# Merge stage of a two-block transformer step: modulation weighed into two buffers, sums as rows

## The edit

The weighing of a unit goes to one of two buffers (`adas[0]`, `adas[1]`; the second lies in a free part of the weight ring). It starts as soon as the first buffer is free, and the first transfer as soon as its target is; the memset is gone. TensorE sums the weighed chunks of a unit two units later, with the column of ones as the held operand and the weighed chunks streamed, three calls of 512 columns to one PSUM row each (`ada_sums`). ScalarE copies the three rows out, and small transfers spread them over 96 rows of 128 numbers; one transpose behind the first w_o tile makes them columns. The loads of gains (`gains`) go behind the stream of `ada_w_2`. The loops of VectorE and ScalarE over the units are written out.

```diff
@@ -118,6 +118,8 @@
 ADA_SHORT = dict(sum=4 + 1, p=1, free=2, into=0)
 ADA_MERGE = dict(sum=4 + 1 + 8 * ADA_S + 1, p=1 + 9, free=2 + 9, into=8 * 16)
+ADA_PIECES = ADA_N * ADA_W // 512
+MERGES = 8
 YG = 6
@@ -417,8 +419,14 @@
         ybuf = [grow[:, :], view(lflat, D, D)]
         acc_t = [view(R, 8192 + D * t, D) for t in range(TT)]
+        dts = sb("dts", [P, 7, TT, SSD_HEADS])
+        dtw = sb("dtw", [P, 4, TT, SSD_HEADS])
+        hexp = [dts[:, :, :, :].rearrange("p a t h -> p (a t h)")[:, 0:T],
+                dtw[:, :, :, :].rearrange("p a t h -> p (a t h)")]
         adaw = [view(xflat, 2048 * i, KD, ADA_W) for i in range(2)]
-        adas = view(R, 18432, ADA_N, ADA_W)
+        adas = [view(R, 18432, ADA_N, ADA_W), view(WR, 4096 + 2048, ADA_N, ADA_W)]
+        ada_pieces = [hexp[0], hexp[1], view(WR, 4096 + 2048 + ADA_N * ADA_W, 512)]
+        mod_rows = prow[0:96, 2, :]
         modx = view(R, 19968, 9 * ADA_C)
         yg = [view(R, D * i, D) for i in range(YG)]
         gate_diag = view(R, 16384, TT * PE_ROWS, P)
@@ -470,10 +478,6 @@
         ortmp = sb("ortmp", [P, 3, TT])
-        dts = sb("dts", [P, 7, TT, SSD_HEADS])
-        dtw = sb("dtw", [P, 4, TT, SSD_HEADS])
-        hexp = [dts[:, :, :, :].rearrange("p a t h -> p (a t h)")[:, 0:T],
-                dtw[:, :, :, :].rearrange("p a t h -> p (a t h)")]
         DT, DA, ACS, ODEC, DEC, CDEC, DSK = range(7)
         gs = [sb(f"gs{i}", [P, 7, TT, HPG]) for i in range(2)]
         rowp = sb("rowp", [P, 3 * SSD_HEADS + N_EXPERTS])
@@ -727,14 +731,14 @@
                 pool.dma_start(lngb[:, 1, :], b.partition_broadcast(P)).then_inc(sem("ln_in"), 16)
                 pool.dma_start(grow[:, :], row(n)).then_inc(sem("ln_in"), 16)
-            gains(0, a["ln1_g"][0], a["ln1_b"][0], "ssd_y_T", 2 * SSD_GROUPS)
+            pool.wait_ge(sem("ssd_cb"), SSD_GROUPS)
             with pool.Fori(0, 4) as i:
                 for c in range(2 * ADA_N):
                     pool.wait_ge(sem("ada_sum"), i * (2 * ADA_N) + (ADA_MERGE["sum"] - 1 + c))
                     src = bass.AP(w_ada_2.tensor, (i >> 1) * (D * 6 * D) + (i & 1) * (2 * ADA_N * ADA_W) + c * ADA_W,
                                   [[6 * D, P], [P * 6 * D, KD], [1, ADA_W]])
                     pool.dma_start(adaw[c % 2], src).then_inc(sem(f"adaw_in{c % 2}"), 16)
+            gains(0, a["ln1_g"][0], a["ln1_b"][0], "ssd_y_p", SSD_GROUPS * TT)
             pool.wait_ge(sem("merge_y"), 8)
             for dst, n in ((h2_scale, 7), (h2_shift, 6)):
                 pool.dma_start(dst, row(n)).then_inc(sem("route_in"), 16)
@@ -866,8 +870,16 @@
                 pe.wait_ge(sem("ada_sum"), step * chunks + past["sum"])
                 for j in range(chunks * ADA_W // P):
-                    last = mm(ps[:, bank, j:j + 1], adas[:, j // 2, (j % 2) * P:(j % 2 + 1) * P], ones[:, 0:1],
+                    last = mm(ps[:, bank, j:j + 1], adas[0][:, j // 2, (j % 2) * P:(j % 2 + 1) * P], ones[:, 0:1],
                               start=True, stop=True)
+                last.then_inc(sem("ada_p"), 1)
+            def ada_sums(u, done):
+                pe.wait_ge(sem("ada_sum"), done)
+                for m in range(ADA_PIECES):
+                    last = mm(ps[0:1, MERGE_BANKS[u][3 - m], :], ones[:, 0:1],
+                              adas[u][:, 2 * m:2 * m + 2, :].rearrange("p c w -> p (c w)"), start=True, stop=True)
                 last.then_inc(sem("ada_p"), 1)
             def turn_in(t, src, src_ready, base=0):
@@ -1032,7 +1044,6 @@
                 have("merge", 2 * u + 1, i)
-                pe.wait_ge(sem("ada_free"), i * 2 + (u + ADA_MERGE["free"] + 1))
                 w = unit("merge", 2 * u + 1, 0, 16, P)
                 for k in range(16):
                     last = mm(ps[:, MERGE_BANKS[u][3], :], w[:, k, :], yT[:, k, :],
@@ -1109,19 +1120,16 @@
             pe.wait_ge(sem("ssd_y_T"), 2 * SSD_GROUPS)
             for u in range(2):
-                ada_columns(ADA_MERGE, ADA_N, u, MERGE_BANKS[u][3])
                 merge_y_in(u, 0)
             with pe.Fori(1, 4) as i:
                 for u in range(2):
                     pe.wait_ge(sem("merge_free"), i * 2 + (u + 1))
-                    ada_columns(ADA_MERGE, ADA_N, i * 2 + u, MERGE_BANKS[u][3])
-                    for n in range(3):
-                        merge_in(u, n, i)
+                    ada_sums(u, i * (2 * ADA_N) + ((u - 1) * ADA_N + ADA_MERGE["sum"]))
+                    merge_in(u, 0, i)
+                    pe.wait_ge(sem("ada_free"), i * 2 + (u - 2 + ADA_MERGE["free"] + 1))
+                    merge_in(u, 1, i)
+                    merge_in(u, 2, i)
                     merge_y_in(u, i)
-            pe.wait_ge(sem("merge_free"), 2 + 7)
-            ada_columns(ADA_MERGE, ADA_N, 8, MERGE_BANKS[0][3])
-            pe.wait_ge(sem("ada_free"), ADA_MERGE["free"] + 9)
             def out_tile(name, src, t, lo, hi):
@@ -1158,10 +1166,16 @@
                 if t == TT - 1:
                     last.then_inc(sem("route_p"), 1)
-            pe.wait_ge(sem("merge_free"), 2 + 8)
+            pe.wait_ge(sem("merge_free"), 1 + MERGES)
+            ada_sums(0, (MERGES - 1) * ADA_N + ADA_MERGE["sum"])
+            pe.wait_ge(sem("merge_free"), 2 + MERGES)
+            ada_sums(1, MERGES * ADA_N + ADA_MERGE["sum"])
+            pe.wait_ge(sem("ada_free"), MERGES + ADA_MERGE["free"])
             have("w_o", 0)
             have("w_o", 1)
             out_tile("w_o", mergedT, 0, 0, 16)
+            pe.wait_ge(sem("mod_rows"), 16 * MERGES * ADA_PIECES)
+            nc.tensor.transpose(ps[:, 7, 0:96], mod_rows, ident[0:96, 0:96]).then_inc(sem("ada_p"), 1)
             pe.wait_ge(sem("mod_ready"), 3)
             nc.tensor.transpose(ps[0:96, 7, 0:P], mod[:, 48:144], ident[:, :]).then_inc(sem("mod_T"), 1)
             out_tile("w_o", mergedT, 1, 0, 16)
@@ -1792,12 +1806,30 @@
                 ssd_turn(c + 1, c, c - 1 if c else None)
             ssd_last_turn(SSD_GROUPS - 1, SSD_GROUPS - 2)
-            with act.Fori(0, 4) as i:
-                for u in range(2):
-                    act.wait_ge(sem("merge_g"), i * 4 + (2 * u + 2))
-                    act.wait_ge(sem("merge_used"), i * 2 + (u + 1))
-                    for n in range(2):
-                        A(mg[:, u, n, :], ps[:, MERGE_BANKS[u][n], :], ACT.Tanh, scale=0.5).then_inc(sem("merge_t"), 1)
+            def ada_pieces_out(step):
+                act.wait_ge(sem("ada_p"), step + (ADA_MERGE["p"] + 1))
+                if step:
+                    act.wait_ge(sem("mod_rows"), 16 * ADA_PIECES * step)
+                for m in range(ADA_PIECES):
+                    link.mark(A(ada_pieces[m][0:1, :], ps[0:1, MERGE_BANKS[step % 2][3 - m], :], ACT.Copy))
+                link.wait()
+                act.sem_inc(sem("ada_free"), 1)
+                for m in range(ADA_PIECES):
+                    at = step * ADA_C + 4 * m
+                    act.dma_start(mod_rows[at:at + 4, :], ada_pieces[m][0:1, :].rearrange("o (r c) -> o r c", r=4)
+                                  ).then_inc(sem("mod_rows"), 16)
+            for step in range(MERGES):
+                u = step % 2
+                if step >= 2:
+                    ada_pieces_out(step - 2)
+                act.wait_ge(sem("merge_g"), 2 * step + 2)
+                act.wait_ge(sem("merge_used"), step + 1)
+                for n in range(2):
+                    A(mg[:, u, n, :], ps[:, MERGE_BANKS[u][n], :], ACT.Tanh, scale=0.5).then_inc(sem("merge_t"), 1)
+            ada_pieces_out(MERGES - 2)
+            ada_pieces_out(MERGES - 1)
             def normalize(n, t):
@@ -2162,20 +2194,20 @@
                 link(V.tensor_copy(modx[:, bass.ds(step * n, n)], ps[:, bank, 0:n]))
                 dve.sem_inc(sem("ada_free"), 1)
-            def weigh_chunks(past, chunks, i, u):
+            def weigh_chunks(past, chunks, i, u, dst):
                 for c in range(chunks):
                     dve.wait_ge(sem(f"adaw_in{c % 2}"),
                                 i * (16 * chunks) + (past["into"] + 8 * chunks * u + 16 * (c // 2 + 1)))
-                    weigh(adas[:, c, :], adaw[c % 2], csil[:, 0:KD] if past is ADA_SHORT else csil[:, KD:2 * KD])
-            V.memset(adas, 0.0).then_inc(sem("ada_sum"), 1)
+                    weigh(dst[:, c, :], adaw[c % 2], csil[:, 0:KD] if past is ADA_SHORT else csil[:, KD:2 * KD])
+            V.memset(adas[0], 0.0).then_inc(sem("ada_sum"), 1)
             with dve.Fori(0, 4) as i:
                 link.enter(i, 8 + 2 + 2 * ADA_S * KD)
                 for u in range(2):
                     take_columns(ADA_SHORT, ADA_S, i * 2 + u, 6 + u)
-                    weigh_chunks(ADA_SHORT, ADA_S, i, u)
+                    weigh_chunks(ADA_SHORT, ADA_S, i, u, adas[0])
                     j = i * 2 + u
                     w = [sc_w[:, n, bass.ds(j, 1)] for n in range(3)]
                     dve.wait_ge(sem("short_p"), i * 4 + (2 * u + 2))
@@ -2385,27 +2417,32 @@
```

(45 more changed lines are left out.)

## The computation

```python
# block 1, end of the mixer; 512 tokens, D = 1024
merged = sigmoid(h @ w_ga) * (y_ssd @ w_ssd_out) + sigmoid(h @ w_gb) * (u_sc @ w_sc_out)
mix = merged @ w_o
x = layer_norm(ALPHA * x + g1 * mix) * ln1_g + ln1_b
# block 2, needed from its first layer on, and computed by the kernel in the stage above
mod = einsum('bd,lde->lbe', silu(c_2), ada_w_2) + ada_b_2[:, None]     # 2 layers x 6144 numbers
```

## Baseline

| what | value |
|---|---|
| time, median of 3 | 3579.95 us (3576.29 to 3584.67) |
| profiled execution: its time / its span | 3581.64 us / 3579.9 us |
| busy over the span: TensorE, VectorE, ScalarE | 91%, 41%, 16% |
| stretch 765 to 842 us: TensorE busy, VectorE busy | 40.16, 48.75 of 77.00 us |
| the same stretch: granted clock, DMA share, rate | 0.70, 0.68, 215 GB/s |
| stretch 883 to 1080 us: TensorE busy, VectorE busy | 194.01, 123.77 of 197.00 us |
| the same stretch: granted clock, DMA share, rate | 0.96, 0.71, 228 GB/s |
| TensorE idle just before the column products at 797.65 and 836.70 us | 20.08, 16.23 us |
| column products of one unit, times 920.93 and 1000.01 us | 4.15, 2.83 us |
| waits of VectorE for `ada_w_2` between 883 and 913 us | 2.44, 2.13, 0.46 us |
| VectorE's last operation of the stage ahead ends | 744.1 us |
| the profile's order for one w_o tile: start, length | 1080.89, 16.56 us |

### Its profile

How to read it: one execution, slowest core, us unless ns; L and a number is a source line. 1 busy time by engine, 2 the same in 40 slices (tenths; PEclk the granted TensorE clock), 3 DMA queues, 4 the chain that set the end, 5 groups by cost and what they waited for, 6 DMA issues and landing times.

```text
span 3579.9 us, 37047 instructions
## 1 busy us (share of the span) xinstructions
PE 3267.4 (91%) x11785; PEld 1659.6 (46%) x11786; DVE 1458.2 (41%) x3373; ACT 569.7 (16%) x1279; POOL 241.9 (7%) x317
## 2 busy tenths in 40 slices
PE   3998999978999589797999898899999899899998
PEld 2454666744445533232333434454444466444443
DVE  6545666546666433233343648531001433411003
ACT  1001222200001112121222224410000133210000
POOL 1000000001112300000100400000000000000000
PEclk9999999988999599898999899999999999899999
DMA  7561313256672379999896811122222124122210
GB/s 251 167 199 48 118 59 118 60 170 196 217 240 102 124 297 377 358 391 368 334 366 253 304 54 59 42 89 94 71 70 59 53 71 138 50 89 71 70 71 24
DMA packets 253717, 563.03 MB, mean 157 GB/s; under 512 B 20682, under 2 KB 148197, under 8 KB 228011
## 3 DMA queue, kind: packets, MB, share of 16 engines
q1 hardware_dynamic: 205994, 397.16, 31.5%
q0 software_dynamic: 40128, 137.19, 11.3%
q10 hardware_dynamic: 7488, 27.27, 1.9%
HBM read 513.24 MB, written 52.50 MB: 158 GB/s over the span
## 4 chain that ended last, share of the span: by engine, by line
PE 83%; DVE 9%; DMA 3%; issue 3%; ACT 1%; SPq 1%; POOL 1%; DVEq 0%; ACTq 0%; POOLq 0%
PE ps L1589 12%; PE ps L1231 10%; PE ps L1604 9%; PE ps L935 6%; PE ps L1024 5%; PE ps L903 5%; PE ps L1252 5%; PE ps L1131 4%; PE ps L1402 3%; PE ps L951 3%; PE ps L1615 3%; PE ps L1038 2%; PE ps L1430 2%; DVE WR L2133 1%; PE ps L1442 1%
## 5 line engine op out<-in xcount | busy, mean ns | idle before, releaser
L1231 PE MATMUL ps<-WR,hT 128*64 x832 | 391.8, 626 | 70.0 <-DVEq L2596 39.9
L1589 PE MATMUL ps<-hT,WR 128*128 128x512 f32 x960 | 412.3, 592 | 0.0
L1232 PE MATMUL ps<-WR,hT 128*64 128x512 f32 x832 | 391.8, 626 | 0.0
L1604 PE MATMUL ps<-WR 128*128 128x512 f32 x768 | 329.9, 592 | 0.0
L1589 PEld LDWEIGHTS ps<-hT,WR 128*128 128x128 f32 x960 | 182.2, 190 | 228.6 <-issue 228.6
L1231 PEld LDWEIGHTS ps<-WR,hT 128*64 128x64 f32 x832 | 118.6, 144 | 328.6 <-issue 328.6
L935 PE MATMUL ps<-hT,WR 128*128 128x512 f32 x512 | 229.2, 602 | 4.1 <-DVE WR L2241 4.1
L2593 DVE COPY WR<-WR 128x1024 f32 x208 | 130.4, 690 | 250.2 <-SPq L584 195.9
L1604 PEld LDWEIGHTS ps<-WR 128*128 128x128 f32 x768 | 145.9, 190 | 183.7 <-issue 183.7
L2133 DVE SCALAR_TENSOR_TENSOR WR<-xr,csil,WR 128x256 f32<-128x256 f32 x448 | 217.2, 485 | 16.0
L2432 DVE TENSOR_TENSOR WR<-ps,grow 128x1024 f32<-128x1024 f32 x20 | 24.5, 1223 | 432.9 <-PE ps L1615 369.3
(11 more groups left out here) (373 smaller groups left out, 4255.2 us busy)
## 6 DMA issues: line engine op xcount, KB each, us to landing
WR<-in_w_gate SPq DMA_DIRECT2D x64, 1024.0 KB
WR<-in_w_up SPq DMA_DIRECT2D x64, 1024.0 KB
WR<-in_w_down SPq DMA_DIRECT2D x64, 1024.0 KB, 11.4
WR<-in_mlp_w SPq DMA_DIRECT2D x32, 2048.0 KB, 8.3
xr<-in_ada_w POOLq DMA_DIRECT2D x48, 1024.0 KB, 5.9
WR<-in_w_in SPq DMA_DIRECT2D x56, 512.0 KB, 6.5
xr<-in_w_ada POOLq DMA_DIRECT2D x16, 1024.0 KB, 5.8
WR<-in_w_in SPq DMA_DIRECT2D x16, 1024.0 KB, 5.4
```

The lines of the kernel that those rows point to most:

```text
L1231: mm(out[0:HALF], xT[u][:, k, 0:HALF], wa[:, :, k, :], start=(k == 0), stop=(k == KD - 1))
L1232: last = mm(out[HALF:P], xT[u][:, k, HALF:P], wb[:, :, k, :], start=(k == 0), stop=(k == KD - 1))
L1589: last = mm(ps[:, n % 8, :], w[:, k, j * P:(j + 1) * P], hT[:, k, :], start=(k == 0), stop=(k == KD - 1))
L1604: last = mm(ps[:, 2 * t + n, :], h1T[:, k, t * P:(t + 1) * P], w[:, k - 4 * u, 512 * n:512 * n + 512], start=(k == 0), stop=False)
```

## On the chip

The edit saved 1.1% of the run time.

| what | before | after |
|---|---|---|
| time, median | 3581.76 us (4 runs) | 3540.94 us (4 runs, 3539.19 to 3544.61) |
| ratio after / before | | 0.9885, 95% interval 0.9868 to 0.9902 |
| profiled execution: time / span | 3581.64 / 3579.9 us | 3539.19 / 3537.5 us |
| first output product starts (after), first columns start (before) | 758.77 us | 757.51 us |
| w_o product starts | 1080.89 us | 1035.27 us |

The kernel is 41 us faster, and the stage that the change rewrites is 44.4 us shorter. What is behind it is the same within 3 us. Timed and profiled once more on another chip, the changed kernel had a ratio of 0.9888 (0.9871 to 0.9904), and there the last part took 2327.5 us, so the 2.7 us that it lost in the table did not show again.

A forecast was written before the change was run, and what follows sets the result against it. VectorE with its transfers, not TensorE, was taken to bound the merge stage. w_o 54 us earlier, less some 3 for the residual, gave a net 51 us, plus a little for the clock: 3527 us, range 3512 to 3547.

The forecast's parts named there:

- TensorE idle in the first units goes: First two units of the merge stage: waits of 20.08 and 16.23 us for modulation weighed in the same unit are taken out.
- TensorE would be done near 1010 us: Merge stage: TensorE's floor, 8 x 13.75 + 6 x 20.71 + 6 x 2.6, about 250 us, ends near 1010.
- A streamed sum takes 2.6 us: TensorE's sums: three streamed 512-wide calls replace 24 short products, estimated at 2.6 us, from 0.86 us a call.
- VectorE with its transfers, not TensorE, sets the end: End of the merge stage: VectorE's weighing and merging with its transfers ends near 1022 us, TensorE near 1010.
- 1 to 2 us a unit more for transfers, merging over near 1022 us: VectorE's chain: faster transfers cost 1 to 2 us a unit, moving the end of merging from near 1012 to 1022.
- Eight units without delay: VectorE's eight units, starting near 744 us, end near 1012 if transfers keep their pace.
- Rate and share: Transfers of the merge stage: 228 GB/s at a DMA share of 0.71 becomes about 270, near 0.84.
- 5 us for two sums and copies behind the last unit: Behind the last unit: two sums and the row copies add 5 us, so w_o starts near 1027, 54 us earlier.
- The residual is held up by 3 us: Behind the first w_o tile: turning rows into columns holds up the residual by some 3 us.
- The way to the other side: Transfers collide with weights: a chunk takes 6.7 us instead of 5, 48 last 322 us, 3588 us; slower 0.03.
- 2 for the clock: Added to the net gain of 51 us: a little for a higher clock where TensorE no longer idles.

## Looking back

### Why the prediction was right, and which term was too small

The main cause of the 41 us is VectorE's chain of weighing and merging, which sets when the product with w_o starts. It began 21.3 us earlier (743.1 instead of 764.5 us), and the 46.8 us that it used to wait for TensorE in the stage (29.0 for output products, 17.8 for the column products) are gone. 18.6 us of that came back as longer waits for transfers (52.2 to 70.8 us), and 4.3 us at the end, where sums and copies now stand between the last merging and w_o (2.7 us before, 7.0 after). 21.3 + 46.8 + 1.2 for the copies of columns that fell away - 18.6 - 4.3 gives 46, and w_o did start 45.6 us earlier.

- **TensorE idle in the first units goes.** Held: 20.08 and 16.23 us of idle were gone. The two parts that bring this were shown one by one. With only the early start undone (the gains loaded first again) the kernel had a ratio of 0.9939 instead of 0.9885 and a stage 24 us longer; with one buffer instead of two, in a kernel with sums as columns, the ratio was 0.9915 instead of 0.9858 and the stage 19 us longer.
- **TensorE would be done near 1010 us.** Held: 1012.4.
- **A streamed sum takes 2.6 us.** Held: 2.73. But that the sums are cheaper is not where the gain came from: with two buffers and the old column form the ratio was 0.9858.
- **VectorE with its transfers, not TensorE, sets the end.** Held. TensorE idled 12.9 us ahead of the last sums; a third buffer for incoming weights cut the waits for transfers to some 4 us, took this idle away and gave a ratio of 0.9854. With one buffer for the weighed chunks again, VectorE's waits for TensorE were back at 47.1 us.
- **1 to 2 us a unit more for transfers, merging over near 1022 us.** The direction was right, the size too small, and this is the step that missed. Merging was over at 1028.3. Eight units without delay had been put at 1012, which leaves 2 us a unit. But the prediction's own terms don't give 1012: 744 us, two units of 33 and six of 29.4, and 2.7 for each merging make 1008. So the allowance should have been 2.5 us a unit, and 4 us of the miss were hidden by that slip, by luck. Rate and share were foreseen as 270 GB/s and 0.84 and came out as 256 and 0.81. It is less the rate than the form of the wait that counts: with two buffers a transfer starts when the weighing before last is over, and has the 4.0 us of one weighing to land in. It took 5.7 to 6.1 us when undisturbed, so VectorE waits some 2.3 us even then, at every second chunk for long stretches (it waited for 32 of the 48 chunks). What a collision adds is waited for as well: the two chunks that came in beside the 2 MB transfers of w_o took 9.73 and 10.10 us, and VectorE waited 6.40 and 6.68 us. Before, the same two transfers of w_o (from 1023.58 us) brought no wait for a chunk above 1.16 us, and behind it VectorE had to wait for TensorE anyway, 2.74 us for the output product and 1.80 us for the columns.
- **5 us for two sums and copies behind the last unit.** 7.0 were measured, though only one of the two sums stood behind the last merging; the other had run at 1012.89. The last one took 5.08 instead of 2.73 us, as the granted clock was 0.53 while it ran, behind 12.9 us of idle, and the copies 1.67 us. This and the late end of merging put w_o at 1035 instead of 1027.
- **The residual is held up by 3 us.** It was: it started 2.9 us behind the end of the first w_o tile instead of 0.1; the tile itself was 2.6 us shorter (14.00 instead of 16.56, at the full clock), which hides it.
- **The way to the other side: a chunk takes 6.7 us instead of 5, and the kernel 3588 us.** It did not come, though it is the same mechanism as the step that missed. From the first weighing to the last merging the 48 chunks took 285.2 us, 21.7 of them for merging, so a chunk took 5.5 us. The 3588 us hold only if merging is taken at its busy time; with the 2.7 us a unit of the forecast the same sum gives about 3592.

The expected 3527 us became 3541, inside the range of 3512 to 3547. The gain was 12 us short of the 53 that were forecast (51, and 2 for the clock). 8.4 of them are the later start of w_o. From w_o to the experts the kernel lost 0.5 us (2.9 for the residual, less 2.6 for the faster tile), where a loss of 1 had been counted (3, less 2 for the clock). The last part was 2.7 us longer in the profiled execution, which the second timing did not show again; and the medians differ by 1.6 us less than the two spans.

The 1 MB chunks, issued by GpSimd, took 6.0 us at the median after the change and 5.9 before, from issue to landing. The Trainium skill, page "DMA: Bandwidth & Descriptors", section "Measured (HBM→SBUF, 128 partitions, SWDGE, issued from GpSimd)", has 6.15 us for a transfer of this size, as the time in which the DMA engines are busy with it; the trace comes within 0.25 us of it.

The sums behind 12.9 us of idle took 5.08 us at a granted clock of 0.53, the seven before them 2.73 or 2.74. The Trainium skill, page "TensorE: Matmul & The Clock Gate", section "HAM oscillation — how this bites in real kernels", says that TensorE falls to the lower of its two clocks in a long wait between bursts of products; the trace agrees.

### What to carry to other kernels

When one engine prepares what another consumes, look at the chain of each alone, from its own start to its own end; the gain of taking them apart is bounded by the slower of the two, and what then stretches it are waits that used to be hidden. Two buffers hide a transfer only if it takes less than the work on one of them: here 6 us against 4, and a third buffer made the stage another 9.5 us shorter. A cheaper form of an operation off the path that ends last is worth nothing until it is on it, and it may bring a wait of its own at the end, as the small transfers did here.

### What the runs showed of the hardware

TensorE's granted clock went with the form of the sums, though there was hardly any idle time. In the four runs with streamed rows of 512 columns, the units that followed one another with less than 1 us idle had a granted clock of 1.00 throughout: 226.87, 226.98 and 227.02 us for six of them, and 189.17 for five. In the four kernels with 24 products of one column at each unit's start it was 0.96 to 0.97 over such a stretch, and the six took 236.9 and 235.3 us in two of them. The loss isn't in the short products alone but in what follows them. Timeline of one such unit, in the kernel with the third incoming buffer and sums as columns, with no idle above 0.4 us ahead of it:

```profile
981.15 3.44 PE L884 MATMUL ps<-ones,WR 128*128 128x1 f32 x24 [0.38 <-PE ps L1052]
984.45 16.75 PE L1039 MATMUL ps<-hT,WR 128*128 128x512 f32 x32
1001.03 7.03 PE L1039 MATMUL ps<-WR 128*128 128x512 f32 x16
```

The projections took 16.75 us where they take 14.00 at the full clock. Not every unit shows it: four of the six in this kernel had columns of 2.83 us, and three of these took 37.7 to 38.0 us in all. With two incoming buffers and columns the first three of six units had a clock of 0.92 and the last three of 1.00. What of the short products does it, and what sets in which units it shows, was not tried.
